# Loading the first operands of two stages in the stage before, two banks for attention's first products, and another order of loads in the latents

### What is the reference?

```python
h  = rmsnorm(x, mix_norm_g) * (1 + sc1) + sh1
z  = h @ w_in                      # split into cq, ckv, k_idx, w_idx, mq, mk, mv, mo, mi, mf
# attention over the 256 keys per query that an indexer picks, 8 heads of 128
q  = rmsnorm(cq, cq_norm_g) @ w_uq
k  = rmsnorm(ckv, ckv_norm_g) @ w_uk
att = softmax(mask(q @ k.T) * scale) @ (rmsnorm(ckv, ckv_norm_g) @ w_uv)
hm = rmsnorm(mlstm(mq, mk, mv, mi, mf), mlstm_norm_g) * sigmoid(mo)
y  = concatenate([att, hm]) @ w_out
x  = x + g1 * y
x  = x + g2 * moe(rmsnorm(x, ffn_norm_g) * (1 + sc2) + sh2)           # 32 experts, top 2
out = rmsnorm(x, final_norm_g)
```

### What does the change do?

- The first column block of `w_out`, row tile 0 of x, the gate row and the first two row tiles of y are loaded during mLSTM, into tiles that both stages share; the out-projection's queue then begins with the other three blocks.
- Head 0's query weights for attention are loaded during the indexer; head 0's eight products alternate between two PSUM banks (PJ and PJ+1).
- In the latents the two weight halves go in the queue ahead of the first tile of h and of the second tile of z.

```diff
@@ mlstm, sync
             for j in range(ZS): load(j, j)
+            sp.dma_start(w_first[:], w_out.rearrange("l (k p) n -> p (l k) n", p=128)[:, :,
+                    0:512]).then_inc(ahead_loaded, 16)
+            sp.dma_start(x_ring[:, 0], x[0, 0:128]).then_inc(ahead_loaded, 16)
+            sp.dma_start(gate_row[:], mod[:, 2*D:3*D].to_broadcast([128, D])).then_inc(ahead_loaded, 16)
...
-            for j in range(ZS): main(NC-ZS+j, j, False)
+            sp.wait_ge(y_stored[0], 16*(NC-ZS)//2+16)
+            sp.dma_start(y_ring[:, 0], y[0:128]).then_inc(ahead_loaded, 16)
+            for j in range(ZS):
+                if j==1:
+                    sp.wait_ge(y_stored[1], 16*(NC-ZS)//2+16)
+                    sp.dma_start(y_ring[:, 1], y[128:256]).then_inc(ahead_loaded, 16)
+                main(NC-ZS+j, j, False)
+            sp.wait_ge(ahead_loaded, 80)
@@ latents, sync
-            for t in range(2): load(t)
-            sp.dma_start(hT[:, 0], h_tiles[0]).then_inc(hT_loaded[0], 16)
+            load(0)
             for i in range(2): sp.dma_start(wz[:, 0, i*8:i*8+8],
                     wv[:, i*8:i*8+8, ZA:ZA+ZN2]).then_inc(w_in_loaded[i], 16)
+            sp.dma_start(hT[:, 0], h_tiles[0]).then_inc(hT_loaded[0], 16)
+            load(1)
             sp.dma_start(hT[:, 1], h_tiles[1]).then_inc(hT_loaded[1], 16)
@@ indexer, sync
             load_w(1)
+            sp.dma_start(wq[:, 0], w_uq.rearrange("l (k p) n -> p (l k) n", p=128)[:, :,
+                    0:HD]).then_inc(head_w_loaded, 16)
@@ attention, sync
-            sp.dma_start(wq[:, 0], wqv[:, :, 0:HD]).then_inc(wqk_loaded[0], 16)
             sp.dma_start(wk[:, 0], wkv[:, :, 0:HD]).then_inc(wqk_loaded[0], 16)
+            sp.sem_inc(wqk_loaded[0], 16)
@@ attention, tensor
             pe.wait_ge(ones_made, 1)
-            pe.wait_ge(wqk_loaded[0], 32)
-            for n in range(PC): project(n, 0, n)
+            for n in range(PC):
+                if n==TQ4: pe.wait_ge(wqk_loaded[0], 32)
+                if n>=2: pe.wait_ge(proj_copied, n)
+                for k in range(Q_TILES if n<TQ4 else KV_TILES):
+                    m=nc.tensor.matmul(ps[:, PJ+n%2], (wq if n<TQ4 else wk)[:, 0, k],
+                            (cqT if n<TQ4 else ckvT)[:, k, n%TQ4*512:(n%TQ4+1)*512], start=(k==0),
+                            stop=(k==(Q_TILES if n<TQ4 else KV_TILES)-1))
+                m.then_inc(proj, 1)
@@ attention, scalar
-            for n in range(PC): copy_projected(n, 0, n)
+            for n in range(PC): copy_projected(n, 0, n, PJ+n%2)
@@ out_projection, sync
-            sp.dma_start(yb[:, 0], yt[0]).then_inc(y_loaded[0], 16)
             wv=w_out.rearrange("l (k p) n -> p (l k) n", p=128)
-            sp.dma_start(w[:, :, 0:512], wv[:, :, 0:512]).then_inc(w_loaded[0], 16)
-            sp.dma_start(xb[:, 0], xt[0]).then_inc(x_loaded[0], 16)
-            sp.dma_start(g1[:], row(2)).then_inc(gate_loaded, 16)
-            sp.dma_start(yb[:, 1], yt[1]).then_inc(y_loaded[1], 16)
-            for n in range(1, 4): sp.dma_start(w[:, :, n*512:(n+1)*512],
+            for s in (*y_loaded, x_loaded[0]): sp.sem_inc(s, 16)
+            for n in range(1, 4): sp.dma_start(w[:, :, (n-1)*512:n*512],
                     wv[:, :, n*512:(n+1)*512]).then_inc(w_loaded[n], 16)
@@ out_projection, tensor
-                        if first: pe.wait_ge(w_loaded[n], 16)
+                        if first and n: pe.wait_ge(w_loaded[n], 16)
...
-                        m=nc.tensor.matmul(ps[:, n], yT[:, j, k], w[:, k, n*512:(n+1)*512], start=(k==0),
-                                stop=(k==KD-1))
+                        m=nc.tensor.matmul(ps[:, n], yT[:, j, k], w[:, k, (n-1)*512:n*512] if n else w0[:, k],
+                                start=(k==0), stop=(k==KD-1))
```

More of the change, by code:

```diff
@@ L333, with mlstm @@
 BIG=1e30
-def mlstm(nc, z, i_b, f_b, norm_g, y):
+def mlstm(nc, z, i_b, f_b, norm_g, y, x, mod, w_out, w_first, y_ring, x_ring, gate_row):
     zt=z.rearrange("(t p) n -> p t n", p=128)
@@ L523, in mlstm @@
         y_stored=[sem(f"y_stored{j}") for j in range(2)]
+        ahead_loaded=sem("out_projection_operands_loaded")
         block=ctx.enter_context(nc.Block())
@@ L760, in dsa @@
         ident=sb("ident", [128, 128])
+        wq=sb("w_uq_h", [128, 2, Q_TILES, HD])
         with ExitStack() as ictx:
@@ L765, in dsa @@
             latents(nc, zt, z, cq_g, ckv_g, cqT, ckvT, kiT, wi, ident, x1, x1n, h_tiles, w_in, wz)
-            indexer(nc, w_qidx, cqT, kiT, wi, bias, h_tiles, w_in, zt, wz)
-        attention(nc, w_uq, w_uk, w_uv, cqT, ckvT, bias, ident, yt, s_col, ada_w, ada_b, mod)
+            indexer(nc, w_qidx, cqT, kiT, wi, bias, h_tiles, w_in, zt, wz, w_uq, wq)
+        attention(nc, wq, w_uq, w_uk, w_uv, cqT, ckvT, bias, ident, yt, s_col, ada_w, ada_b, mod)
 Z0=TT//2
@@ L932, in _, with indexer @@
             dve.wait_ge(wi_ready, 1)
-def indexer(nc, w_qidx, cqT, kiT, wi, bias, h_tiles, w_in, zt, wz):
+def indexer(nc, w_qidx, cqT, kiT, wi, bias, h_tiles, w_in, zt, wz, w_uq, wq):
     RR=4
@@ L959, in indexer @@
         SCORE_BANKS, Z_BANK, PB=4, 4, 7
+        head_w_loaded=sem("head_0_weights_loaded")
         w_loaded=sem("w_loaded")
@@ L1028, in _ @@
                 sp.wait_ge(hT_loaded[j], 16*ZT//2+16)
+            sp.wait_ge(head_w_loaded, 16)
         @block.gpsimd
@@ L1170, in _, with attention @@
                         ALU.mult).then_inc(biased, 1)
-def attention(nc, w_uq, w_uk, w_uv, cqT, ckvT, bias, ident, yt, s_col, ada_w, ada_b, mod):
+def attention(nc, wq, w_uq, w_uk, w_uv, cqT, ckvT, bias, ident, yt, s_col, ada_w, ada_b, mod):
     SCALE=float(HD)**-0.5
@@ L1184, in attention @@
         sem=semaphores(nc, ctx, "att")
-        wq=sb("w_uq_h", [128, 2, Q_TILES, HD])
         wk=sb("w_uk_h", [128, 2, KV_TILES, HD])
@@ L1393, in _, with copy_projected @@
             act.sem_inc(proj_copied, 1)
-            def copy_projected(n, nj, count):
+            def copy_projected(n, nj, count, bank=PJ):
                 act.wait_ge(proj, count+2)
                 nc.scalar.copy((qT, kT)[n//TQ4][:, nj, (n%TQ4)*512:(n%TQ4)*512+512],
-                        ps[:, PJ]).then_inc(proj_copied, 1)
+                        ps[:, bank]).then_inc(proj_copied, 1)
             def body(gg, hh):
@@ L1501, in out_projection @@
 def out_projection(nc, y, x, mod, w_out, norm_g, router_w, router_b, x1, xn, ffn_cols, ident, side, slot_table,
-        pair_rows, tile_rows, tile_expert, new_expert, tiles_used):
+        pair_rows, tile_rows, tile_expert, new_expert, tiles_used, w0, yb, xb, g1):
     yt=y.rearrange("(t p) d -> t p d", p=128)
@@ L1513, in out_projection @@
         sem=semaphores(nc, ctx, "op")
[L1514 to L1517, removed]
+        w=sb("w_out", [128, KD, D-512])
         gated=sb("gated", [128, 2, 512])
@@ L1558, in out_projection @@
         rows_loaded=sem("rows_loaded")
-        gate_loaded=sem("gate_loaded")
         rw_loaded=sem("router_w_loaded")
@@ L1816, in _ @@
                     in1=ps[:, LB, 0:KD], op0=ALU.add, op1=ALU.mult).then_inc(cols_ready, 1)
-            dve.wait_ge(gate_loaded, 16)
             n=[0]
@@ L2231, in hybrid_layer @@
         dsa(nc, s_col, ada_w, ada_b, mod, z, h_tiles, w_in, cq_norm_g, ckv_norm_g, w_uq, w_uk, w_uv, w_qidx, y, x1, xn)
-    mlstm(nc, z, mlstm_i_b, mlstm_f_b, mlstm_norm_g, y)
-    with ExitStack() as ctx:
-        sb = lambda n, s, d=F32: ctx.enter_context(nc.sbuf_tensor(n, s, d))
+    with ExitStack() as kept:
+        sb = lambda n, s, d=F32: kept.enter_context(nc.sbuf_tensor(n, s, d))
         ident = sb("ident", [128, 128])
@@ L2242, in hybrid_layer @@
         tiles_used = sb("tiles_used", [1, 3], I32)
-        out_projection(nc, y, x, mod, w_out, ffn_norm_g, router_w, router_b, x1, xn, ffn_cols, ident, side, slot_table,
-                pair_rows, tile_rows, tile_expert, new_expert, tiles_used)
+        with ExitStack() as ctx:
+            sb = lambda n, s, d=F32: ctx.enter_context(nc.sbuf_tensor(n, s, d))
+            w_first = sb("w_out_first", [128, KD, 512])
+            y_ring = sb("y_ring", [128, 2, D])
+            x_ring = sb("x_ring", [128, 2, D])
+            gate_row = sb("gate1_row", [128, D])
+            mlstm(nc, z, mlstm_i_b, mlstm_f_b, mlstm_norm_g, y, x, mod, w_out, w_first, y_ring, x_ring, gate_row)
+            out_projection(nc, y, x, mod, w_out, ffn_norm_g, router_w, router_b, x1, xn, ffn_cols, ident, side,
+                    slot_table, pair_rows, tile_rows, tile_expert, new_expert, tiles_used, w_first, y_ring, x_ring,
+                    gate_row)
         experts(nc, xn, ffn_cols, mod, w_gate_up, w_down, ident, side, slot_table, pair_rows, tile_rows, tile_expert,
```

### What did one profiled run look like?

How to read it: one execution, slowest core, us unless ns; L and a number is a source line. 1 busy time by engine, 2 the same in 40 slices (tenths; PEclk the granted TensorE clock), 3 DMA queues, 4 the chain that set the end, 5 groups by cost and what they waited for, 6 DMA issues and landing times. The chain is left out here.

```text
span 6393.0 us, 72372 instructions
## 1 busy us (share of the span) xinstructions
PE 5932.6 (93%) x23539; PEld 2899.3 (45%) x23539; DVE 2321.4 (36%) x5654; ACT 1187.8 (19%) x2717; POOL 1208.7 (19%) x1181
## 2 busy tenths in 40 slices
PE   7998999999999899999678999996999999999992
PEld 1554555554554466666553444443333333333331
DVE  0301478787888443343471222222111111111112
ACT  0402111111211133333351111111010100010102
POOL 0000000000000588988200000001111111111110
PEclk9999999999999999999798999998999999999996
DMA  6523333323332322222155111115776567887676
GB/s 252 173 73 119 129 112 118 111 96 119 103 96 96 97 86 89 86 85 88 61 166 195 61 71 74 58 71 217 267 254 239 199 205 260 317 317 270 241 262 263
DMA packets 314592, 990.13 MB, mean 155 GB/s; under 512 B 35096, under 2 KB 136318, under 8 KB 263198
## 3 DMA queue, kind: packets, MB, share of 16 engines
q1 hardware_dynamic: 267568, 822.72, 35.2%
q0 software_dynamic: 42544, 157.05, 8.8%
q10 hardware_dynamic: 4160, 6.91, 0.3%
HBM read 825.88 MB, written 160.71 MB: 154 GB/s over the span
## 5 line engine op out<-in xcount | busy, mean ns | idle before, releaser
L1054 PE MATMUL idx_ps<-w_in_ring,idx_hT_tiles 128*128 128x440 f32 x3328 | 1251.0, 535 | 0.0
L2089 PE MATMUL ex_ps<-ex_w_gate_up,ex_xT 128*64 128x512 f32 x5248 | 1159.2, 598 | 33.9 <-DMA ex_w_gate_up<-in_w_gate_up_dram 31.7
L1722 PE MATMUL op_ps<-op_w_out,op_yT 128*128 128x512 f32 x2048 | 902.6, 595 | 12.0 <-issue 10.3
L1054 PEld LDWEIGHTS idx_ps<-w_in_ring,idx_hT_tiles 128*128 128x128 f32 x3328 | 625.1, 190 | 613.9 <-issue 613.2
L2089 PEld LDWEIGHTS ex_ps<-ex_w_gate_up,ex_xT 128*64 128x64 f32 x5248 | 371.4, 138 | 760.6 <-issue 704.3
L1143 DVE TENSOR_SCALAR_CACHE_REDUCE idx_equal<-idx_isc,idx_threshold_bits 128x384 bf16<-128x384 f32 (+13 forms) x434 | 642.0, 1479 | 15.5
L2105 PE MATMUL ex_ps<-ex_w_down,ex_actT 128*64 128x512 f32 x2624 | 583.7, 597 | 5.2 <-issue 3.2
L1722 PEld LDWEIGHTS op_ps<-op_w_out,op_yT 128*128 128x128 f32 x2048 | 381.5, 191 | 455.0 <-issue 453.1
L2158 DVE TENSOR_TENSOR ex_gate_sig<-ex_ps,ex_sigmoid 128x256 f32<-128x256 f32 x82 | 34.8, 425 | 1110.3 <-ACT ex_sigmoid L2129 1110.3
L1275 POOL TENSOR_SCALAR att_ada_w_ring<-att_ada_w_ring,silu_c 128x512 f32<-128x512 f32 x256 | 397.6, 1562 | 42.7 <-DMA att_ada_w_ring<-in_ada_w_dram 38.3
L312 PE MATMUL in_acc<-in_w_in_ring,in_hT 128*128 128x420 f32 x1024 | 366.2, 519 | 3.1 <-DMA in_w_in_ring<-in_w_in_dram 3.1
(11 more groups left out here) (329 smaller groups left out, 5439.4 us busy)
## 6 DMA issues: line engine op xcount, KB each, us to landing
ex_w_gate_up<-in_w_gate_up_dram SPq DMA_DIRECT2D x256, 1024.0 KB, 12.0
ex_w_down<-in_w_down_dram SPq DMA_DIRECT2D x128, 1024.0 KB, 8.0
idx_hT_tiles<-h_tiles SPq DMA_DIRECT2D x106, 1024.0 KB, 5.2
att_ada_w_ring<-in_ada_w_dram POOLq DMA_DIRECT2D x128, 512.0 KB, 4.0
mod_ada_w_ring<-in_ada_w_dram SPq DMA_DIRECT2D x8, 4096.0 KB, 25.1
z<-idx_z_stage SPq DMA_DIRECT2D x104, 220.0 KB, 5.3
w_in_ring<-in_w_in_dram SPq DMA_DIRECT2D x6, 3520.0 KB, 14.3
in_w_in_ring<-in_x_dram SPq DMA_DIRECT2D x16, 1024.0 KB, 7.8
```

Source lines behind the costliest of these rows:

```text
L1054: t=nc.tensor.matmul(ps[:, Z_BANK+j, 0:ZN2], hT[:, j, k], wz[:, cb%2, k], start=(k==0), stop=(k==KD-1))
L1722: m=nc.tensor.matmul(ps[:, n], yT[:, j, k], w[:, k, n*512:(n+1)*512], start=(k==0), stop=(k==KD-1))
L2089: m=nc.tensor.matmul(ps[g*64:(g+1)*64, GU].rearrange("p (u c) -> p u c", u=2), xT[:, j, k, h*64:(h+1)*64], w[:, :, g], start=(k==0), stop= ...
```

### How long did it take before?

| | before |
|---|---|
| time, median of 3 (us) | 6383.81 |
| the profiled execution's time; its span (us) | 6394.77; 6393.0 |
| TensorE matmul busy | 5932.6 us, 93% |
| VectorE, ScalarE, GpSimd busy | 36%, 19%, 19% |
| mean granted clock of TensorE (1 is full) | 0.965 |
| transfers from 553 to 582 us (start of the latents) | 8.25 MB, mean 285 GB/s |
| of these: halves of `w_in`; tiles of h; tiles of z | 2 of 1760 KB; 2 of 1024 KB; 4 of 416 KB |
| transfers from 3360 to 3420 us (start of the out-projection) | 21.47 MB, mean 358 GB/s |

### What was expected?

The prediction took TensorE's matmul stream as the bound once a stage has begun, the change acting on idle time at three stage starts: 10 + 13 - 2 = 21 us less, so 6363 us, range 6354 to 6374.

### Faster or slower?

The kernel needs nearly the same time, 0.35% less.

The changed kernel took 6364.23 us (median of 7 runs, 6351.31 to 6376.27) against 6383.81 (7 runs, 6379.22 to 6388.41). The ratio is 0.9965, 95% interval 0.9954 to 0.9976: 15 to 29 us less. The profiled execution took 6356.01 us, at the lower end of its runs, and that of before 6394.77, above all seven of its own, so the spans of the two traces lie 38.7 us apart where the medians lie 19.6 us apart. The stages have to be read one by one.

What follows compares the result with a forecast made beforehand.

Steps and rivals of the forecast that it cites:

- Attention: Start of attention: early query weights and two PSUM banks were to give about 10 us.
- the earlier begin: Attention's start: with head 0's query weights already there, TensorE begins near 2137.9 instead of 2141.45, 3.5 us.
- the second bank: Attention's first products: two banks hide drain and copy, about 0.9 us at each of seven changes, 6 us.
- Out-projection: Start of the out-projection: with y and weights resident, matmuls begin near 3371 instead of 3384.02, 13 us, no new wait.
- Latents: Start of the latents: the first product waits for the h tile behind both weight halves, a loss of 2 us.
- mLSTM and the 6 MB: mLSTM: the moved 6 MB and y rows travel beside its chunks in a mostly idle queue, no cost counted.
- The way to a slower kernel: 6 MB delay mLSTM's second chunk 16 us, latents start 14 us later: 6391 us; chance 0.03 of over 0.2% slower.

Runs made afterwards that it cites:

- attention's part alone: The kernel before with only head 0's query weights loaded in the indexer and two banks for its first eight products: 6374.52 us, ratio 0.9982.
- out-projection's part alone: The kernel before with only the first w_out block, x, gate row and two y tiles loaded during mLSTM: 6372.88 us against 6383.64, ratio 0.9987.

### Why the prediction held in the sum, and where it was off

The prediction was 6363 us, 21 us less than before; measured were 6364.2 and 19.6 us (interval 15 to 29). The main cause of the gain is that TensorE no longer stands idle for first operands at the starts of the out-projection and of attention. The largest single piece is the first 4 MB block of `w_out`: with that block alone loaded in the out-projection again, the first product came 14.2 us behind the parameter transpose (TensorE's first matmul of that stage), against 4.7 us with the whole change and 18.2 us before.

- Attention, said: 10 us, 3.5 from the earlier begin and 6 from the second bank. Measured: 10.1 us from the memset to V's first product (34.5 to 24.4), of which 3.3 are the begin (4.0 to 0.6 us behind the memset) and 6.7 the products (30.5 to 23.8). Both steps came out within 1 us; they were not run apart. With attention's part alone the kernel took 6 to 17 us less. The Trainium skill, PSUM — Partial Sum Buffer, section "Summary: rules for kernel authors", tells one to aim a matmul at another bank than the one being read; the trace agrees, with 32 matmuls in one run of 16.06 us where each eight used to be followed by 0.68 us of waiting.
- Out-projection, said: 13 us, the matmuls beginning right behind the transposes of y and no new wait. The earlier first product was right (18.2 to 4.7 us, 13.5 less), but the term was sized too small, as two more gains were left out. The kernel before also waited 1.7 us for the second weight block, behind x, the gate row and a tile of y in the queue; with these loaded early that wait was gone, even in the kernel that loaded the first block late again. And in the executions whose granted clock was 1.00 there, the first 32 matmuls took 14.0 instead of 16.1 us. From the parameter transpose to the experts' first product the change saved 15.4 us (out-projection's part alone, clock 0.86 at the first matmuls) to 17.6 us (whole change, clock 1.00).
- Latents, said: a loss of 2 us, since the first product needs the tile of h behind both weight halves. Direction and mechanism were right, the size was 3.2 us (34.3 to 37.5 us from the stage's first load to the product of the third row tile). The stage did not take it up later: latents and indexer together took 1588.0 us, 1584.6 before. With the old order put back into the changed kernel the 34.4 us came back; with the tile of h between the halves it was 33.5 us. "Weights first" moved the operand that comes last, the tile of h, farther back.
- mLSTM and the 6 MB, said: no cost, its queue being mostly idle. That held: the wait for chunk loads was 8.9 us, 9.6 before. The way to a slower kernel, a chunk held up for 16 us behind those transfers and the latents 14 us later, did not occur.

The three stretches add up to 10.1 + 15.4 (or 17.6) - 3.2 = 22.3 (or 24.5) us, inside the interval of the timed runs. So the prediction's close median owes a little to chance: one term was 2 to 5 us too small and one 1 us too kind, and the timed gain of 19.6 us lies 3 to 5 us below the sum of the stretches. The spans of the two profiled executions differ by 38.7 us; of the 14 us beyond the three stretches, 6 lie in mLSTM and 8 in the experts. mLSTM's 6 go with the granted clock: with identical code, the same early loads included, it took 203 us from its first load of a chunk to the parameter transpose at a clock of 0.93 and 211 us at 0.89, and without the early loads 209 us at 0.89. In the experts the same 8692 matmuls took 10.5 us less of TensorE's time, while its idle time there grew by 2.8 us. The lengths of that stage (1888.5 to 1897.1 us over seven executions) show no relation to the change: with all of the early loads in mLSTM they were 1889.4 to 1895.1 in four executions, and 1890.6 in one without any. What makes them scatter was not separated.

What stays open: the out-projection's part alone was timed at 2 to 15 us less (the medians differ by 10.8), while its one trace shows 15.4 us in the stretch, at the edge of that interval.

### What carries over to other kernels?

At a stage start, look for the one operand that lands last and for what is queued ahead of it. Here loading a 4 MB block in the stage before was worth 9.5 us at the first product (14.2 to 4.7), and the stage before took no longer for it. Look as well at what lies between the first and the second operand: moving that away took off another 1.7 us. Putting "the big transfer first" helps only if the small operand that the same product needs isn't put behind all of it. Here it cost 3.2 us. When two single traces differ by more than the timed medians, as here by 38.7 us against 19.6, compare stage lengths over several executions before any of it is credited to the change.

### What was not expected of the hardware?

The same code scatters by tens of us from execution to execution, and its slower executions have the lower granted clock. The kernel before ran from 6371.36 us at a mean granted clock of 0.969 to 6395.85 us at 0.964 in 23 runs. The whole change ran from 6351.31 us at 0.970 to 6376.27 us at 0.966 in seven, and the out-projection's part alone from 6358.88 us at 0.969 to 6392.08 us at 0.963 in twelve. And the same 32 matmuls behind nearly the same idle time (13.5 to 13.7 us) took 14.0 us at full clock or 16.2 us with a part of them at the lower of TensorE's two levels.
